# The product of the two feed-forward rows made by GpSimd instead of VectorE

**Profile.** The page is one execution under the profiler, slowest core; times in us unless marked ns, Lnnn a source line. Parts: engine busy times, 40 slices in busy tenths (PEclk is TensorE's granted clock), DMA queues, the critical chain, the costliest instruction groups (busy, mean ns, idle before and its releaser), DMA issues.

```text
span 2950.1 us, 58949 instructions; the slowest of 8 cores (2940.4 to 2950.1 us)
## 1 busy us (share of the span) xinstructions
PE 2869.8 (97%) x22059; PEld 2068.5 (70%) x22059; DVE 1899.0 (64%) x3097; ACT 964.0 (33%) x1528; POOL 524.1 (18%) x751
## 2 busy tenths in 40 slices
PE   6899998999999999999999999999999999999997
PEld 3566665877777777766666666668777777777664
DVE  3475529777777676764544853478777777777456
ACT  4123122332232222345541412224232223223465
POOL 0130142000000000024322302400000000001531
PEclk9999999999999999999999999999999999999998
DMA  8634687468778778685356357765777877786833
GB/s 191 154 77 73 107 162 143 70 168 197 184 187 201 180 193 187 166 175 113 58 112 130 63 90 125 145 123 107 181 191 191 199 188 186 194 194 136 180 64 130
DMA packets 180871, 436.33 MB, mean 148 GB/s; under 512 B 41328, under 2 KB 76912, under 8 KB 180592
## 3 DMA queue, kind: packets, MB, share of 16 engines
q0 software_dynamic: 70016, 213.48, 42.5%
q1 hardware_dynamic: 105552, 212.10, 23.4%
q10 hardware_dynamic: 5024, 6.98, 0.9%
HBM read 535.62 MB, written 102.48 MB: 216 GB/s over the span
## 4 chain that ended last, share of the span: by engine, by line
PE 90%; DVE 3%; DMA 3%; ACT 1%; issue 1%; SPq 0%; DVEq 0%; POOL 0%; ACTq 0%; POOLq 0%
PE ps L478 47%; PE ps L710 35%; PE ps L673 6%; PE ps L579 2%; DMA wb<-w_up 1%; DMA h<-xT 1%; DVE xa L1393 0%; DVE h L1586 0%; DVE xb L1393 0%; DMA wb<-w_in 0%; SPq L1820 0%; DMA wb<-w_out 0%; DMA xb<-U 0%; DVE U L1305 0%; ACT L911 0%
## 5 line engine op out<-in xcount | busy, mean ns | idle before, releaser
L478 PE MATMUL ps<-xa,wb 128*128 128x364 bf16 (+7 forms) x4800 | 742.6, 314 | 29.0 <-DMA wb<-w_in 16.6
L478 PE MATMUL ps<-xb,wb 128*128 128x364 bf16 (+5 forms) x4800 | 735.6, 313 | 8.6 <-DMA wb<-w_up 5.6
L478 PEld LDWEIGHTS ps<-xa,wb 128*128 128x128 bf16 x4800 | 467.6, 98 | 285.3 <-issue 38.4
L478 PEld LDWEIGHTS ps<-xb,wb 128*128 128x128 bf16 x4800 | 467.6, 98 | 259.3 <-issue 13.0
L1494 DVE SCALAR_TENSOR_TENSOR h<-h,cstt 128x1056 f32<-128x1056 f32 (+1 forms) x328 | 426.0, 1299 | 66.8 <-ACT h L1082 49.3
L1045 ACT ACTIVATE h<-ps 128x540 f32<-128x540 f32 (+1 forms) x328 | 201.0, 613 | 768.3 <-PE ps L710 768.2
L1697 POOL DMA_DIRECT2D wb<-w_up x176 | 95.3, 542 | 1381.0 <-PE ps L710 1278.8
L710 PE MATMUL ps<-U,h 128*128 128x270 bf16 (+1 forms) x2624 | 330.9, 278 | 4.8 <-DVE xa L1541 3.8
L710 PEld LDWEIGHTS ps<-U,h 128*128 128x128 bf16 x2624 | 256.5, 98 | 52.4 <-issue 5.6
L1082 ACT ACTIVATE h<-h,cstt 128x1072 f32<-128x1072 f32 (+1 forms) x164 | 192.8, 1175 | 291.7 <-DVE h L1472 284.0
L1472 DVE TENSOR_TENSOR h<-ps,h 128x540 f32<-128x540 f32 (+1 forms) x164 | 116.2, 709 | 221.8 <-PE ps L710 206.0
(11 more groups left out here) (166 smaller groups left out, 2691.7 us busy)
## 6 DMA issues: line engine op xcount, KB each, us to landing
wb<-w_up POOLq DMA_DIRECT2D x176, 512.0 KB, 7.2
wb<-w_in POOLq DMA_DIRECT2D x68, 512.0 KB, 6.8
h<-hspill SPq DMA_DIRECT2D x64, 536.0 KB, 6.2
hspill<-h SPq DMA_DIRECT2D x64, 536.0 KB, 4.4
h<-hspill SPq DMA_DIRECT2D x64, 520.0 KB, 5.9
hspill<-h SPq DMA_DIRECT2D x64, 520.0 KB, 4.3
wb<-w_down POOLq DMA_DIRECT2D x64, 512.0 KB, 8.5
wb<-w_out POOLq DMA_DIRECT2D x32, 512.0 KB, 9.4
```

Of the source, the lines that this page charges most:

```text
L478: ins = e.matmul(out, lhsT=lhs(k), rhs=rhs(k), start=first and k == ks[0], stop=key is not None and k == ks[-1])
```

**Starting point.**

| | us |
|---|---|
| time, median of 3 (lowest to highest) | 2952.37 (2951.29 to 2953.92) |
| span of the profiled execution, slowest core | 2950.1 |
| spans of the 8 cores | 2940.4 to 2950.1 |
| TensorE busy | 2869.8 (97%) |
| VectorE busy | 1899.0 (64%) |
| ScalarE busy | 964.0 (33%) |
| GpSimd busy | 524.1 (18%) |

**Computes.**

```python
# ---- gated ConvFFN ----
hn = rmsnorm(h, norm_ffn)
up = hn @ w_up                                             # (B, S, 2*D_FF)
upc, new_ffn = causal_dwconv(st_ffn, up, ffn_conv)
h = h + (jax.nn.silu(upc[..., :D_FF]) * upc[..., D_FF:]) @ w_down
```

**Modification.** For units 3 to 38 of 41 the product of the two rows is taken from VectorE's program and put into GpSimd's, between the weight loads: ahead of the load of the second w_up tile of a later unit. It counts on a new semaphore, `g_act`. Units 39 to 43 keep VectorE. Those who waited for the product wait for the new semaphore where it applies (ScalarE's tap rows, TensorE's down projection).

```diff
+        def acted(l, j):
+
+            return g_act.at(l, j) if PLAIN <= j < FC - 5 else v_act.at(l, j)
+
+        def acts_before(j):
+
+            return range(j - 4, j - 3) if PLAIN + 4 <= j <= 10 else range(7, 9) if j == 11 else range(j - 3, j - 2) if 11 < j < FC - 2 else ()
+
...
 # TensorE, down
-                    p.wait_ge(*v_act.at(l, FST[q] + FGS[q] - 1))
+                    p.wait_ge(*(v_act.at(l, PLAIN - 1, 2)))
+                    p.wait_ge(*acted(l, FST[q] + FGS[q] - 1))
...
 # TensorE, down_last
+                        p.wait_ge(*g_act.at(l, FC - 6))
...
 # ScalarE, tap_row (for the first row; the second has j - 1 for j - 2)
-                    a.wait_ge(*(v_act.at(l, j - 2) if j - 2 >= PLAIN else v_act.at(l, PLAIN - 1, 2)))
+                    a.wait_ge(*(acted(l, j - 2) if j - 2 >= PLAIN else v_act.at(l, PLAIN - 1, 2)))
...
 # VectorE, ffn
                     if older is not None:
                         tap_row(l, older, 1)
-                        act_row(l, older)
+                        if older >= FC - 5:
+                            act_row(l, older)
...
 # GpSimd, load
                 name, t, nt, k0, nk = TILES[i]
+                if name == "w_up" and t % (2 * FC) >= FC:
+                    for j in acts_before(t % FC):
+                        act_row(l, j)
...
+            def act_row(l, j):
+                lo = fb(l, 0)[0]
+                n = W - lo
+                if j == PLAIN:
+                    g.wait_ge(*v_act.at(l, PLAIN - 1, 2))
+                g.wait_ge(*a_gate.at(l, "ffn", j))
+                g.wait_ge(*v_tap.at(l, j, 1, "sample"))
+                e.tensor_tensor(out=CT[l][:, j % 16, lo:W], in0=row_acc(j, 0)[:, 0:n], in1=row_acc(j, 1)[:, 0:n], op=ALU.mult).then_inc(*g_act.up(l, j))
```

More of the change, by code:

```diff
@@ L227 @@
         "v_set", "v_row", "v_bank", "v_gate", "v_diag", "v_conv", "v_ln", "v_cat", "v_sc", "v_pool", "v_res", "v_hist", "v_tap", "v_act",
-        "v_emb", "v_norm", "g_sum", "a_quad", "v_down", "v_quad", "v_wsum",
+        "v_emb", "v_norm", "g_sum", "g_act", "a_quad", "v_down", "v_quad", "v_wsum",
         "s_gain", "s_cst", "s_hist", "s_hp0", "s_hp1", "s_hs", "s_hf", "s_fo0", "s_fo1", "s_ns", "s_old", "s_wpl", "s_ptb", "s_ptw", "s_y0", "s_y1"]
@@ L278, in build_program @@
          v_set, v_row, v_bank, v_gate, v_diag, v_conv, v_ln, v_cat, v_sc, v_pool, v_res, v_hist, v_tap, v_act,
-         v_emb, v_norm, g_sum, a_quad, v_down, v_quad, v_wsum,
-         s_gain, s_cst, s_hist, s_hp0, s_hp1, s_hs, s_hf, s_fo0, s_fo1, s_ns, s_old, s_wpl, s_ptb, s_ptw, s_y0, s_y1) = [signals[n] for n in SEMS[:49]]
+         v_emb, v_norm, g_sum, g_act, a_quad, v_down, v_quad, v_wsum,
+         s_gain, s_cst, s_hist, s_hp0, s_hp1, s_hs, s_hf, s_fo0, s_fo1, s_ns, s_old, s_wpl, s_ptb, s_ptw, s_y0, s_y1) = [signals[n] for n in SEMS[:50]]
         s_st = [signals[f"s_st{i}"] for i in range(3)]
@@ L1080, in tap_row @@
                     a.wait_ge(*v_quad.at(l, "C22", j))
-                    a.wait_ge(*(v_act.at(l, j - 1) if j - 1 >= PLAIN else v_act.at(l, PLAIN - 1, 2)))
+                    a.wait_ge(*(acted(l, j - 1) if j - 1 >= PLAIN else v_act.at(l, PLAIN - 1, 2)))
                 e.activation(out=row_acc(j, i)[:, 0:n], in_=up_row(l, j, i)[:, 8:8 + n], func=AF.Identity, scale=cs("ffw", (l * FC + j) * 6 + 3 * i + 2)).then_inc(*a_tap.up(l, j, i))
```

**Estimate beforehand.** TensorE was taken to bound the feed-forward stage; 4.8 us a layer less slack left stalls of about 4.3 us, 8.6 us in all, giving 2961 us, 8 times in 10 between 2951 and 2965 us; slower by over 0.2% at 63%.

**Outcome.** Change in run time: +0.27%.

The changed kernel took 2962.9 us (median of seven) against 2952.7 us for the kernel before (median of seven); the ratio is 1.0027 with a 95% interval of 1.0015 to 1.0039, which is 4.4 to 11.5 us slower. The profiled execution of the changed kernel had spans of 2951.7 to 2958.7 us on its cores.

The account below looks back on a forecast made before the run.

Parts of the forecast that it names:

- The bound: Feed-forward stage: TensorE has hardly an idle microsecond, so the 1.28 us VectorE gives up per unit buys nothing by itself.
- The main cause: Units 5 to 8 of each layer: GpSimd's product holds VectorE's weight sums; TensorE stalls about 4.3 us a layer.
- The row on which the prediction leant: Late in the second layer: a VectorE operation of 0.41 us took 3.05 us, until three GpSimd additions had ended.
- The size of a collision: Units 5 to 8: GpSimd's product of 2.5 us starts the sums about 1.2 us later, 4.8 us a layer.
- The slack: Units 5 to 8: slack takes 0.4 to 0.7 us off the 4.8 us a layer; 0.37 us read in unit 8.
- Units from 9 on: VectorE waits 2.98 us for TensorE per unit, sums come after GpSimd has finished, loads stay on time; nothing lost.
- The sum: Both layers together: TensorE stalls of about 4.3 us a layer, 8.6 us in all.

**Why the prediction was right, and which of its terms were off.**

**The bound.** The prediction said that TensorE bounds the feed-forward stage and that taking work from VectorE buys nothing there. That held: VectorE's busy time fell by 51 us (1899.0 to 1847.7), and none of TensorE's units became shorter, on any core. In one unit VectorE's relief alone buys a little: with GpSimd's products of units 3 to 6 made for 16 columns only, which holds no sum, unit 8 of the second layer took 12.60 us in place of 12.86.

**The main cause.** It said that GpSimd's product would hold VectorE's weight sums in units 5 to 8 of each layer (the tight ones, in which no down projection runs and the products of units 3 to 6 are made), and that TensorE would stall for it. This is the cause of the measured loss, and four runs show it. With only the products of units 3 to 6 on GpSimd the kernel took 2960.2 us, ratio 1.0021 (1.0011 to 1.0030); with these alone back on VectorE and 32 products left on GpSimd it took 2954.0 us, ratio 1.0001 (0.9991 to 1.0010). With GpSimd's operation at the same place but 16 columns long, the rest of the product left out, the kernel took 2955.2 us, ratio 1.0005 (0.9994 to 1.0015), and TensorE's stretch from unit 5 to its last unit in the first layer was 741.6 us, against 744.6 with the full product and 741.41 before; with the operation doubled the stretch grew to 755 us. That TensorE waits for a late product of GpSimd's instead is set aside: with only these four products on GpSimd no engine's wait ended with one of them, on any core, and the loss was there. The trace shows the contact itself: a weight sum of 0.69 us that starts 0.64 us after GpSimd's product takes 2.76 us and ends 0.55 us after it.

The Trainium skill, in "SBUF — State Buffer", section "Who interferes with whom", says that a VectorE instruction with two SBUF inputs contends with a GpSimd instruction that reads SBUF, and that the one that comes second is blocked rather than slowed. The trace agrees, with the 2.76 us above, and with the first sum, which began 0.15 us ahead of the product and took its usual 0.69 us, while the product took 2.85 us in place of 2.46.

The row on which the prediction leant for this, VectorE's operation of 0.41 us that took 3.05 us beside three GpSimd additions in the kernel before, is not quite such a meeting. That operation reads one tensor and a column of constants, not two tensors, and it is recorded as starting 0.39 us ahead of the additions (2750.64 and 2751.03 us), while GpSimd was still issuing a weight load. So here the one recorded first was held. It showed that GpSimd can hold VectorE. That it holds an operation on two tensors stood in other rows of the same trace (0.59 us alone, 1.20 us beside a GpSimd addition), and for the weight sums the changed kernel showed it.

**The size of a collision was over-estimated.** The prediction charged 1.2 us a cycle: 2.5 us of GpSimd's product less 1.28 us of VectorE's own. The 2.5 us was right (2.46 measured). But it took all four sums to start behind the product. The first sum slipped in ahead, and one sum was held for 2.07 us where VectorE's own 1.28 us had gone. The delay was 0.75 us a cycle: VectorE's combine, its first addition of a unit's matmul results, came every 13.73 instead of 12.98 us. Only in the last tight cycle, unit 8's, was it 0.99 us (15.09 less 14.10), and there not by the weight sums: GpSimd's product stood behind a load that waits for TensorE, came 7 us into the cycle, and held the sum of the state rows, 2.74 instead of 0.42 us. The four add up to 3.24 us a layer where the prediction had 4.8.

**The slack was smaller.** It subtracted 0.4 to 0.7 us a layer. It had read 0.37 us in unit 8, from VectorE's addition to TensorE's product that needs the same ScalarE copy; none of its rows gives the 0.7. Of the 0.37 us, 0.15 us stay between the two in the changed kernel, where TensorE had waited just before (590.73 less 590.58 us), so 0.22 us were slack. The wait itself was for something else: TensorE's first product of a unit needs the PSUM banks that VectorE's combine frees. Before the change it started 0.48 us after that combine had ended (590.54 after 590.06 us), and in the changed kernel, where it waited, 0.25 us after it (588.89 after 588.64 us). In the lines of the kernel before, the unit's first product is the second half of the 32 matmuls and starts 1.84 us behind the first:

```profile
588.70 3.85 PE L710 MATMUL ps<-xa,wb 128*128 128x270 bf16 x32
589.35 0.71 DVE L1472 TENSOR_TENSOR h<-ps,h 128x540 f32<-128x540 f32 x1
```

3.24 less these 0.23 us gives 3.01; the first layer lost 3.02 us in units 6 to 8.

**Units from 9 on were said to lose nothing.** Nearly so: the first down projection of each layer, in unit 9, waits for GpSimd's product of unit 7 and starts 0.2 us later. The waits that look worst in this cycle, 6.7 us of ScalarE for GpSimd and 4.6 us of VectorE for ScalarE, are absorbed but for these 0.2 us: with them and with the products of units 3 to 6 back on VectorE the kernel took 2954.0 us. GpSimd's product also meets VectorE's state sums (2.5 us instead of 0.42) and tap operations (1.6 us instead of 1.3) in later units, but VectorE still waits for TensorE there, for 2.48 us in the cycle of such a meeting (at 906 us). The loads stayed on time: TensorE's waits for w_up were 5.6 us, 8.8 before.

**A term that was missing: TensorE's clock.** Behind the wait of 1.96 us at the end of unit 8 the granted clock fell to 0.50, the level of 1.2 GHz, for 3.4 us in 5 of 16 cases (8 cores, 2 layers), at a cost of 1.67 us each; in the other 11 the same wait left it at 2.4 GHz.

**The sum.** Predicted 8.6 us for both layers; measured 3.2 and 3.3 to 3.5 us, or 4.9 and 5.0 to 5.2 with a clock episode: 6.5 to 8.4 us by core. The smaller collisions and the missing clock term partly cancelled, so that the nearness of 2961 us is in part luck. The measured ratio of 1.0027 is 8.0 us, with an interval of 4.4 to 11.5, and cannot tell these sums apart; nor can single spans, as before the change those of the 8 cores lay 9.7 us apart with equal stretches.

**What to carry to other kernels.**

Before work is moved from VectorE to an idle GpSimd, look at which VectorE operations will stand beside it. If they read two operands from SBUF, VectorE is not rid of the time: here 1.28 us went, 2.07 us came back. A row of this case shows the hold on a VectorE operation with one tensor operand as well (0.41 us alone, 3.05 us beside three GpSimd additions). Then ask for the slack of the exact cycles in which they meet, not for the stage's busy share: VectorE was busy 71% of the stage's middle (356.87 of 500 us), and four cycles without slack decided the result. From unit 9 on, where VectorE waited 3 us for TensorE in each cycle, the move cost 0.2 us a layer and bought nothing either.

**What the runs showed of the hardware.**

- GpSimd's product of two f32 rows of 1072 columns took 2.46 us where VectorE took 1.28.
- An operation of VectorE with one operand in PSUM is not held. In the trace of the kernel before (core 5), 49 adds of a PSUM and an SBUF operand of 364 columns that overlapped a GpSimd addition by over 0.15 us took 0.536 us (median), as did the 74 that did not overlap one; of the operations on 364 columns with both tensors in SBUF that scale and weight a row (line 1393), 12 with an overlap of over 0.2 us took 1.20 us against 0.59 for 48 alone.
- The hold is not all one way. The product that met a running first sum is recorded as 2.83 to 2.86 us in the first layer of the changed kernel, and as 2.46 us (median) elsewhere.
- A wait of TensorE of under 2 us was enough for the lower clock in 5 cases and not in 11 others of one execution, on cores that run the same program with the same wait. The Trainium skill, in "TensorE: Matmul & The Clock Gate", section "HAM oscillation — how this bites in real kernels", tells of the clock falling again in TensorE's waits for data, of about 3 to 5 us each, so that the next work starts cold. The trace agrees in that the work behind the wait ran cold: on core 0 the granted clock was 0.50 from 2046 to 2048 us, behind the wait that ended at 2044.76 us. It differs in the wait, which was of 1.96 us here.
